# Output projection of a latent-attention layer started with two chunks at once, with the last two heads moved behind both; gate tanh in pieces, weight splits moved, key factors' root head by head

## The diff under test

The first two output chunks are done together: pairs 0 to 13 of chunk 0, pairs 0 to 13 of chunk 1, then the last two pairs of each. Head 14's output still stands at pair 9 of chunk 0 and head 15's transposes at pair 12; head 15's output moves from pair 14 of chunk 0 to pair 3 of chunk 1. The second gate tanh is done in two halves between the first group's key tiles, where two weight splits go too, instead of all of it ahead of the keys; the first gate tanh is in two halves as well, and a one-column tanh stands where the tables are copied out. The splits of units 6 and 7 move from head 1 to head 2, 8 and 9 from head 2 to head 5, 10 and 11 from head 5 to head 6. GpSimd raises one head's factors (128 x 4) ahead of each head's scaling, in place of a group's 128 x 16 ahead of its first head.

```diff
--- before.py
+++ after.py
@@ -28,7 +28,7 @@
 BAND = 128
 WIN = OWN + BAND
 Q_TILES = ((0, OWN, S - P), (OWN, P, S))
-UNITS_BY_HEAD = {1: 8, 2: 10, 5: 12, 9: 14, 10: 16, 13: 18, 14: 20}
+UNITS_BY_HEAD = {2: 8, 5: 10, 6: 12, 9: 14, 10: 16, 13: 18, 14: 20}
 EPS = 1e-6
 THETA = 500000.0
 NEG = -1e30
@@ -576,17 +576,15 @@
             factors(F_C, TT)
             factors(F_Q, 2)
 
-            def key_factors(g):
+            def key_factors(g, e):
                 pool.wait_ge(s_kmean, g + 1)
-                v = k_mean[:, :, :].rearrange("p t h -> p (t h)")
-                inverse_root(rk[:, g % 2, :, :].rearrange("p t h -> p (t h)"), v, TT * A_GRP).then_inc(s_rk, 1)
+                inverse_root(rk[:, g % 2, :, e], k_mean[:, :, e], TT).then_inc(s_rk, 1)
 
             def scaled_keys(h):
 
                 g = h // A_GRP
-                if h % A_GRP == 0:
-                    key_factors(g)
-                    pool.wait_ge(s_rk, g + 1)
+                key_factors(g, h % A_GRP)
+                pool.wait_ge(s_rk, h + 1)
                 if h >= 2:
                     pool.wait_ge(s_ktr, 2 * h - 2)
                 at = h % A_GRP * NOPE
@@ -731,11 +729,13 @@
                     copy(sin_t[:, q * TW:(q + 1) * TW], bank[4 + q][:, 0:TW])
                     copy(cos_t[:, q * TW:(q + 1) * TW], bank[4 + q][:, TW:2 * TW]).then_inc(s_tab, 1)
 
-            def gate_tanh(b):
+            def gate_tanh(b, half):
                 act.wait_ge(s_gm, b + 1)
                 if b:
                     act.wait_ge(s_gate, 1)
-                nc.scalar.activation(th[:, :, :], gate[:, 8 * b:8 * b + 8, :], ACT.Tanh, scale=0.5).then_inc(s_th, 1)
+                at = 8 * b + 4 * half
+                nc.scalar.activation(th[:, 4 * half:4 * half + 4, :], gate[:, at:at + 4, :], ACT.Tanh,
+                                     scale=0.5).then_inc(s_th, 1)
 
             def latents_high(j):
                 act.wait_ge(s_cn, j + 1)
@@ -778,6 +778,7 @@
                 if j == 3:
                     latent_query_squares(j)
                     tables_out()
+                    nc.scalar.activation(den[:, 0:1], gains[:, 0:1], ACT.Tanh)
                     square(kr_sq[0:ROPE, :], kr0[0:ROPE, :]).then_inc(s_krsq, 1)
 
             for j in range(KD):
@@ -789,8 +790,8 @@
                 if j == 3:
                     act.wait_ge(s_cqn, 1)
                     copy(cq[:, :, 0:WIN], cq_raw[:, :, :]).then_inc(s_cqh, 1)
-                if j == 9:
-                    gate_tanh(0)
+                if j in (9, 10):
+                    gate_tanh(0, j - 9)
                 for i in queries_after(j):
                     splits(end_qup(i))
                     second_half(queries_at[i])
@@ -803,7 +804,6 @@
                         head_pair_rotated(i // 3 - 1)
             queries_gained(Q_CHUNKS - 1)
             head_pair_rotated(PAIRS_A - 1)
-            gate_tanh(1)
 
             def keys(g):
 
@@ -813,6 +813,9 @@
                     if g or t:
                         act.wait_ge(s_kss, TT * g + t)
                     square(k_sq[:, :], key_bank(g, t)[:, :]).then_inc(s_kc, 1)
+                    if g == 0 and t < 2:
+                        splits(unit("kup", 0) + RING_A - 2 + t)
+                        gate_tanh(1, t)
 
             def keys_high(h):
                 act.wait_ge(s_ktr, 2 * h + 1)
@@ -827,7 +830,7 @@
                     tile_ready(act, "vup", s_v, g, t)
                     copy(v_tok[:, t, :], value_bank(g, t)[:, :]).then_inc(s_va, 1)
 
-            splits(unit("kup", 0) + RING_A - 1)
+            splits(unit("kup", 0) + RING_A - 3)
             act.wait_ge(s_cl, KL)
             act.wait_ge(s_ql, A_HEADS)
             keys(0)
@@ -1217,7 +1220,7 @@
 
             def gate_silu(b):
 
-                dve.wait_ge(s_th, b + 1)
+                dve.wait_ge(s_th, 2 * b + 2)
                 v = gate[:, 8 * b:8 * b + 8, :]
                 nc.vector.scalar_tensor_tensor(out=v, in0=th[:, :, :], scalar=1.0, in1=v, op0=ALU.add,
                                                op1=ALU.mult).then_inc(s_gate, 1)
@@ -1255,7 +1258,7 @@
                     rest(cq[:, :, WIN:2 * WIN], cq_raw[:, :, :], cq[:, :, 0:WIN]).then_inc(s_cql, 1)
                 if j == 8:
                     gate_scaled(0)
-                if j == 10:
+                if j == 11:
                     gate_silu(0)
                 for i in queries_after(j):
                     splits(end_qup(i))
@@ -1276,7 +1279,6 @@
             queries_low(Q_CHUNKS - 2)
             queries_low(Q_CHUNKS - 1)
             head_pair_low(PAIRS_A - 1)
-            gate_silu(1)
 
             def keys(g):
 
@@ -1286,6 +1288,10 @@
                     dve.wait_ge(s_kc, TT * g + t + 1)
                     nc.vector.tensor_reduce(k_ss[:, t, :], k_sq[:, :].rearrange("p (h d) -> p h d", d=NOPE), AX_X,
                                             ALU.add).then_inc(s_kss, 1)
+                    if g == 0 and t < 2:
+                        splits(unit("kup", 0) + RING_A - 2 + t)
+                    if g == 0 and t == 2:
+                        gate_silu(1)
                 dve.wait_ge(s_kss, TT * g + TT)
                 nc.vector.scalar_tensor_tensor(out=k_mean[:, :, :], in0=k_ss[:, :, :], scalar=1.0 / QK,
                                                in1=kr_mean[:, :].unsqueeze(2).to_broadcast([P, TT, A_GRP]),
@@ -1927,17 +1933,39 @@
                 if h + 2 < A_HEADS and (h + 2) % A_GRP >= 2:
                     key_transposes(h + 2)
 
-            def last_heads(k):
-
-                if k == 9:
-                    outputs(A_HEADS - 2)
-                if k == 12:
-                    transposed_probs(A_HEADS - 1)
-                if k == A_HEADS - 2:
-                    outputs(A_HEADS - 1)
-                pe.wait_ge(s_ogl, k + 1)
-
-            window_chunk(N_WO, rows_of("wo", 0), halves(qn), last_heads)
+            def projected(j, first, last):
+
+                n, tiles, acts = N_WO + j, rows_of("wo", j), halves(qn)
+                dst = out_bank(n)
+                for k in range(first, last):
+                    r, at = tiles[k]
+                    w_hi, w_lo = weights(r)
+                    cols = slice(at * P, (at + 1) * P)
+                    both, highs = acts(k)
+                    if j == 0:
+                        if k == 9:
+                            outputs(A_HEADS - 2)
+                        if k == 12:
+                            transposed_probs(A_HEADS - 1)
+                        pe.wait_ge(s_ogl, k + 1)
+                    elif k == 3:
+                        outputs(A_HEADS - 1)
+                    wide = dst[:, 0:2 * WIN].rearrange("p (a w) -> p a w", a=2)
+                    if k < KD - 1:
+                        nc.tensor.matmul(wide, w_hi[:, cols], both, start=k == 0, stop=False)
+                    mm = nc.tensor.matmul(dst[:, 0:WIN], w_lo[:, cols], highs, start=False, stop=False)
+                    if k == KD - 1:
+                        mm = nc.tensor.matmul(wide, w_hi[:, cols], both, start=False, stop=True)
+                        mm.then_inc(s_used, 1 + j)
+                    elif k == 7 and j == 0:
+                        mm.then_inc(s_used, 1)
+
+            bank_free(N_WO)
+            projected(0, 0, KD - 2)
+            bank_free(N_WO + 1)
+            projected(1, 0, KD - 2)
+            projected(0, KD - 2, KD)
+            projected(1, KD - 2, KD)
 
             for table, dst in ((cos_t, bank[6]), (sin_t, bank[7])):
                 for t, at in enumerate((0, WIN - P)):
@@ -1953,7 +1981,7 @@
                                              ident)
                 mm.then_inc(s_x1t, 1)
 
-            for j in range(1, KD):
+            for j in range(2, KD):
                 n = N_WO + j
                 window_chunk(n, rows_of("wo", j), halves(qn))
                 if j % 4 == 1 and j > 4:
```

## The program it belongs to

```python
def mla_mixer(h, cos, sin, w_in, g_qa, w_q_up, g_kva, w_kv_up, g_qn, g_kn, w_o):
    ...
    kv = (rms_norm(c_kv, g_kva) @ w_kv_up).reshape(B, S, MLA_HEADS, MLA_NOPE + MLA_V)
    k_nope, v = jnp.split(kv, [MLA_NOPE], axis=-1)
    k = jnp.concatenate([k_nope, jnp.broadcast_to(k_rope[:, :, None, :], (B, S, MLA_HEADS, MLA_ROPE))], axis=-1)
    q = rms_norm(q, g_qn)
    k = rms_norm(k, g_kn)
    ...
    o = dense_causal_attention(q, k, v).reshape(B, S, MLA_WIDTH)
    return (o * jax.nn.silu(gate)) @ w_o
```

## Baseline

| what | value |
|---|---|
| time, median of 3 runs | 643.99 us (642.16 to 660.12) |
| the profiled execution: its time, span of its slowest core | 638.63 us, 636.6 us |
| TensorE busy | 595.9 us, 94% of the span |
| VectorE, ScalarE, GpSimd busy | 53%, 48%, 21% |
| granted TensorE clock, mean of a core | 0.996 to 1.0 |
| one split of a unit: ScalarE, VectorE | 1053 ns, 1231 ns |
| gate tanh of eight chunks, ScalarE, at 213.8 us | 1.49 us |
| TensorE waiting by the waits view, all together | about 36 us |
| layer 0's heads; its output projection | 212 to 391 us; 386 to 471 us |

### Profiler output for the unedited kernel

How to read it: one execution, slowest core, us unless ns; L and a number is a source line. 1 busy time by engine, 2 the same in 40 slices (tenths; PEclk the granted TensorE clock), 3 DMA queues, 4 the chain that set the end, 5 groups by cost and what they waited for, 6 DMA issues and landing times.

```text
span 636.6 us, 8884 instructions; the slowest of 8 cores (630.7 to 636.6 us)
## 1 busy us (share of the span) xinstructions
PE 595.9 (94%) x3388; PEld 458.4 (72%) x3388; DVE 337.5 (53%) x634; ACT 303.4 (48%) x584; POOL 136.6 (21%) x154
## 2 busy tenths in 40 slices
PE   4899999999999897999999998989999999999985
PEld 3688999999999686788888887979973333444420
DVE  4562658877687837562645655448620243652211
ACT  5565475666677636453545645447720212423100
POOL 0380101000000182550821803123320111200000
PEclk9999999999899999999999999999999999999999
DMA  8986466776567236202112048997794999999996
GB/s 251 338 286 198 151 212 193 209 199 197 141 199 219 72 107 193 67 1 68 65 33 101 1 116 247 298 329 252 220 303 136 263 276 289 332 339 321 340 338 195
DMA packets 35786, 128.76 MB, mean 202 GB/s; under 512 B 4000, under 2 KB 4256, under 8 KB 35744
## 3 DMA queue, kind: packets, MB, share of 16 engines
q1 hardware_dynamic: 35744, 128.20, 65.0%
HBM read 127.65 MB, written 0.52 MB: 201 GB/s over the span
## 4 chain that ended last, share of the span: by engine, by line
PE 64%; issue 11%; DMA 8%; DVE 6%; ACT 5%; POOL 4%; SPq 1%; ACTq 0%; DVEq 0%; POOLq 0%
PE bank L1634 18%; PE bank L2005 10%; PE bank L1638 9%; PE bank L1990 5%; DMA raw_c<-in_wob 3%; DMA raw_a<-in_ckv 3%; PE bank L1994 3%; PE bank L1655 2%; PE bank L1657 2%; PE bank L1656 2%; DMA raw_a<-in_wo 2%; POOL rk L540 2%; PE bank L1903 2%; DVE low_a L1042 1%; ACT prob L842 1%
## 5 line engine op out<-in xcount | busy, mean ns | idle before, releaser
L1042 DVE TENSOR_TENSOR low_a<-raw_a,high_a 128x1024 fp32r<-128x1024 f32 x108 | 130.2, 1231 | 66.0 <-ACT high_a L651 65.7
L651 ACT ACTIVATE high_a<-raw_a 128x1024 fp32r<-128x1024 f32 x110 | 112.5, 1053 | 39.0 <-DMA raw_a<-in_wo 25.5
L1634 PE MATMUL bank<-xq,high_a 128*128 128x384 f32 x320 | 95.8, 366 | 0.0
L1634 PE MATMUL bank<-qn,high_a 128*128 128x384 f32 x256 | 74.9, 362 | 3.0 <-DVE x L1398 1.6
L1638 PE MATMUL bank<-xq,low_a 128*128 128x192 f32 x320 | 77.7, 253 | 0.0
L1638 PE MATMUL bank<-qn,low_a 128*128 128x192 f32 x256 | 62.1, 252 | 1.2 <-POOL qn L600 1.2
L1638 PEld LDWEIGHTS bank<-xq,low_a 128*128 128x128 f32 x320 | 61.3, 192 | 0.0
L1634 PEld LDWEIGHTS bank<-xq,high_a 128*128 128x128 f32 x320 | 60.5, 190 | 0.1
L1655 PE MATMUL bank<-high_a,c_hi 128*128 128x512 f32 x128 | 51.1, 400 | 4.1 <-DVE kr_l L1042 2.4
L1634 PEld LDWEIGHTS bank<-qn,high_a 128*128 128x128 f32 x256 | 47.4, 188 | 4.3 <-DVE x L1398 2.5
L1657 PE MATMUL bank<-high_a,c_lo 128*128 128x512 f32 x128 | 50.0, 390 | 0.0
(11 more groups left out here) (280 smaller groups left out, 1141.8 us busy)
## 6 DMA issues: line engine op xcount, KB each, us to landing
raw_a<-in_gate SPq DMA_DIRECT2D x32, 512.0 KB, 4.3
raw_a<-in_wo SPq DMA_DIRECT2D x32, 512.0 KB, 4.9
raw_b<-in_bin SPq DMA_DIRECT2D x30, 512.0 KB, 8.8
raw_c<-in_bin SPq DMA_DIRECT2D x30, 512.0 KB, 10.4
raw_c<-in_wob SPq DMA_DIRECT2D x18, 512.0 KB, 19.0
raw_b<-in_wob SPq DMA_DIRECT2D x14, 512.0 KB, 19.2
raw_a<-in_qup SPq DMA_DIRECT2D x12, 512.0 KB, 4.3
raw_a<-in_ckv SPq DMA_DIRECT2D x10, 512.0 KB, 15.5
```

Source lines behind the costliest of these rows:

```text
L651: return nc.scalar.activation(dst, src, ACT.Copy)
L1042: return nc.vector.tensor_tensor(dst, src, high.bitcast(F32), ALU.subtract)
L1634: return nc.tensor.matmul(dst[:, 0:2 * WIN].rearrange("p (a w) -> p a w", a=2), w_hi[:, cols], both, start=first, stop=last)
```

## Timing with the edit

The edit saved 0.6% of the run time.

The changed kernel took 638.75 us (median of four runs, 638.38 to 639.3), the kernel before 643.61 us on the same chip. The ratio is 0.994 with an interval of 0.9923 to 0.9957: some 3.9 us less, between 2.8 and 5.0.

What follows compares the result with a forecast made beforehand. TensorE was taken to bound every touched stretch, so its waits count: 1.7 + 2.4 + 3.6 - 1.2 + 0.3 = 6.8 us, less about 1 us for new waits, about 6 us: 638 us, range 634 to 643.5 us.

Steps and rivals of the forecast that it cites:

- the tanh and the splits: At the first two groups of keys: waits of 1.7 and 2.4 us go, less about 1 us for new waits.
- the other two parts: Powers head by head: 3.6 us saved, 1.2 us charged; output chunks 0 and 1 together: 0.3 us saved.
- TensorE bounds every stretch at the full granted clock: Every stretch the change touches: TensorE bounds it at full clock, so its few waits are what counts.
- The second group's keys wait 2.4 us behind four splits in a row: Heads 1 and 2: putting off two of four splits removes the 2.4 us wait for the lows.
- The first group's keys wait 1.7 us behind the tanh: First group's keys: with the tanh in halves behind the key squares, the 1.7 us wait goes.
- A power of four columns frees 1.4 us at each group's start: Scaled keys at groups' first heads: three waits, 3.6 us, go; 1.2 us charged for the fourth wait growing.
- the way to the other side: Longer GpSimd sequence holds up scaled keys, 1.5 us at 4 to 6 heads; later loads cost 2 us: 646 us.
- The pair fills 1.3 us of idle time: End of output chunk 0: chunk 1 fills 1.3 us idle, but later loads leave 0.3 us gain.

## Afterwards

### Why the prediction's total held and its terms did not

The prediction was 638 us, 6 us less. Measured were 638.75 us, and 3.9 us less by the ratio (2.8 to 5.0). The range held by luck, because the misses offset each other: the tanh and the splits were put at 3.1 us and gave 7.0, the other two parts were put at a gain of 2.7 us and cost 3.4. **What made the kernel faster is the tanh in pieces and the moved weight splits: with these two alone it took 633.8 us against 640.7 us before, 7.0 us less (ratio 0.9891). The other two parts, the powers head by head and the two output chunks together, gave back about 1.5 and 1.9 us.** The costs are near their noise by the ratios (about 1.4 us either way); the traces show where each arises.

- *TensorE bounds every stretch at the full granted clock, so only its waits count.* The clock was not full everywhere. Behind the 2.1 us wait for `q_g` in the gate stage it fell to half on four of the eight cores before the change, and behind the 2.1 us wait for the scaled keys on five of them after it; each time this cost those cores some 1.6 us more than the wait.
- *The second group's keys wait 2.4 us behind four splits in a row; putting two off removes it, with 1 us charged for new waits.* Right in mechanism, and too careful: with the splits moved alone, in the kernel before, it was 3.7 us faster (2.5 to 4.8), the wait was gone, and no new one came in the heads.
- *The first group's keys wait 1.7 us behind the tanh; in halves it goes.* The wait went. The term was too small, about 3.3 us by the runs, as it left out the first gate tanh. TensorE had waited 2.1 us for `q_g`, the queries with their gain, behind it, and the clock had fallen behind that wait on half of the cores; with the tanh in pieces both are gone on all eight. ScalarE's trace before:

```profile
155.76 0.33 ACT L651 ACTIVATE tmp<-bank 128x192 f32<-128x192 f32 x1 [2.18 <-PE bank L1634]
156.11 1.28 ACT L738 ACT_TABLE_LOAD   x1
157.41 1.49 ACT L738 ACTIVATE th<-gate 128x1536 f32<-128x1536 f32 x1
158.80 1.04 ACT L651 ACTIVATE high_a<-raw_a 128x1024 fp32r<-128x1024 f32 x1
```

  After the change the one-column tanh takes the 1.28 us table load at 94 us and the first half tanh is 0.84 us, so the 2.77 us between two pieces of ScalarE's stream become 0.84:

```profile
94.25 1.28 ACT L781 ACT_TABLE_LOAD   x1
95.54 0.20 ACT L781 ACTIVATE den<-gains 128x1 f32<-128x1 f32 x1
...
158.34 0.84 ACT L737 ACTIVATE th<-gate 128x768 f32<-128x768 f32 x1
```

  The earlier load seems to cost something at 94 us: TensorE's wait for `diag`, a small matrix of factors, at 108 us, behind VectorE's splits, which come later, grew from 0.3 to 1.2 us. With the splits moved alone it stayed at 0.3 us, and every kernel with the tanh in pieces has 1.2 us or more; the load was not moved by itself. The Trainium skill, page "ScalarE: Activation LUTs", section "What ACT_TABLE_LOAD costs", gives about 1283 ns for the load; the traces agree with 1.28 us.
- *A power of four columns frees 1.4 us at each group's start, removes 3.6 us of waits, and costs 1.2 us elsewhere.* This step failed. The power was even cheaper than the 1.48 us assumed (1.02 us), but the gain was read at the first head alone. GpSimd goes through a head in 3.8 us without the power and 4.9 us with it, and TensorE asks for the keys of a group's second head 4.9 us after the first and for those of the third 3.0 us later: 7.9 us for two heads, where GpSimd now needs 9.8 and needed 7.6. So the 1.22 us wait at a group's first head went, one of 1.43 us came at its third, and the wait in the first group grew from 1.0 to 2.1 us: in all 6.5 us instead of 4.7. Behind that grown wait came the lower clock, on five of the eight cores. With the group's power put back the changed kernel took 635.16 us, a ratio of 0.992 instead of 0.994, the waits were 5.3 us, and the clock stayed full there on all eight cores. That the longer GpSimd sequence holds up later heads was named in the prediction as the way to the other side, at far more than it cost.
- *The pair fills 1.3 us of idle time and loses 1.0 of it to late loads: 0.3 us.* The mechanism was right and the sign wrong: it loses 1.9 us more than it fills. The load of the projection's weight unit 7 needs the slot of unit 1, which is free only when chunk 0 ends, now together with chunk 1. The DMA engines' share fell to 0.37 in the last 5 us of the pair, and the loads that should have gone then came in a bunch with the next layer's prefetch. The runs show both halves of it: with chunk 0 alone again 634.63 us (ratio 0.9914), and with the pair kept and six prefetch loads moved behind 632.39 us (ratio 0.9875); TensorE's waits for the projection's joins and splits, mean of the eight cores, fell from 5.3 to 2.5 and 2.1 us. With the prefetch moved and no pair it was 0.9914, so the pair is worth some 2.5 us (roughly 0 to 5 by the ends of the two intervals) once the loads do not compete. The two prefetch runs with and without the pair were made on different chips, each against the kernel before on its own.

What stays open: the traces account for 1.2 us on the median core where the ratio says 3.9 us. The profiled execution of the kernel before was faster than its other runs, and it was not found out in which stage those differ. The lower clock may be part of it, as a trace holds one execution, with 1.6 us more on some cores and not on others. Why one core's clock falls behind a wait of 2.1 us and another's does not, no run here shows.

### What to carry to other kernels

A result made in one piece for several users can be cut up only if the engine's time for each user, with the piece in it, stays under the time in which the users ask; work out that period for every user, not the delay of the first. Take the time at which a user asks without its own wait in it. When two pieces of work are interleaved, look at which buffers they give back only at their end, and at which loads wait for those: idle time filled on one engine can come back as a bunch of late loads. And a long operation in an in-order stream, with a table load in front of it, is worth cutting and loading ahead wherever another engine waits for what stands behind it. Look at the granted clock behind each wait of TensorE, core by core: here a wait of 2.1 us cost some cores 1.6 us more.

### What was not expected of the hardware

The same wait of 2.1 us, at the same point of the same kernel, was followed by half the granted clock for about 3.5 us on some cores and by the full clock on others; the second group's wait of 2.4 us was followed by the full clock on all eight.

The cost of a GpSimd power was not steady by its shape: 128x4 took 1.02 us on the key means here and 1.48 us on the norm factors of the same kernel, 64x8 took 1.63 us and 128x16 2.91 us. And moving six loads of 512 KB by some 30 us changed nothing that shows without the pair (0.9914 either way, on two chips), and was worth 4.2 us (0.994 to 0.9875, of 640.7 us) with the pair, where a bunch of loads stood in front of a waiting engine.
